# Two logarithm buffers and a new order of work in the first attention, and a counter row written without a queue drain

## What was changed

In the first attention the logarithm tile `work0` becomes two tiles that units use in turn, so the logarithm of a unit waits for the scan of the unit before the last instead of the last. TensorE issues a slot's score first, then the transposition and the sum over values (before: sum, transposition, score). ScalarE takes the logarithm ahead of the exponent, and for stick-breaking units it also takes over two copies out of PSUM from VectorE: the output's and the transposed probabilities'. In block two VectorE writes the zeros of the bias tile, in an earlier slot of its own, and GpSimd waits on that and writes the row of places with no drain ahead of it. The second attention keeps one logarithm tile.

```diff
--- before.py
+++ after.py
@@ -1124,7 +1124,7 @@
             p.kT, p.qT = (sb_kT, mla_kT), (sb_qT, mla_qT)
             p.shared = shared
             p.s_ps, p.t_ps, p.o_ps, p.k_ps, p.q_ps = s_ps, t_ps, o_ps, k_ps, q_ps
-            p.work0, p.work1, p.probs, p.probsT = (scratch[:, i * p.n_max:(i + 1) * p.n_max] for i in range(4))
+            p.work1, p.probs, p.probsT, *p.work0 = (scratch[:, at:at + p.n_max] for at in range(0, scratch.shape[-1], p.n_max))
             return p
 
         peak, total, recip = sb("peak", [P, 2]), sb("total", [P, 2]), sb("recip", [P, 2])
@@ -1215,9 +1215,9 @@
             kind, h, tb, n = unit_of(p, u)
             if kind:
                 return
-            s, o = p.s_ps[u % len(p.s_ps)][:, 0:n], p.work0[:, 0:n]
+            s, o = p.s_ps[u % len(p.s_ps)][:, 0:n], p.work0[u % len(p.work0)][:, 0:n]
             act.wait_ge(scored, u + 1)
-            after(act, ready_for_exp, u)
+            after(act, ready_for_exp, u - len(p.work0) + 1)
             nc.scalar.activation(o, s, ACT.Abs)
             act.drain()
             nc.scalar.activation(o, o, ACT.Exp, scale=-1.0)
@@ -1233,11 +1233,11 @@
                 nc.vector.tensor_reduce(peak[:, u % 2:u % 2 + 1], s, AX, ALU.max, negate=True).then_inc(ready_for_exp, 1)
                 return
             dve.wait_ge(logged, u // UNITS * (UNITS // 2) + u % UNITS + 1)
-            nc.vector.scalar_tensor_tensor(out=p.work0[:, 0:n], in0=s, scalar=0.0, in1=p.work0[:, 0:n], op0=ALU.max,
-                                           op1=ALU.add)
+            work0 = p.work0[u % len(p.work0)][:, 0:n]
+            nc.vector.scalar_tensor_tensor(out=work0, in0=s, scalar=0.0, in1=work0, op0=ALU.max, op1=ALU.add)
             dve.drain()
             after(dve, probs_ready, u)
-            nc.vector.tensor_tensor_scan(p.work1[:, 0:n][:, ::-1], ones[:, 0:n], p.work0[:, 0:n][:, ::-1], 0.0,
+            nc.vector.tensor_tensor_scan(p.work1[:, 0:n][:, ::-1], ones[:, 0:n], work0[:, ::-1], 0.0,
                                          ALU.mult, ALU.add)
             dve.drain()
             nc.vector.tensor_tensor(p.work1[:, 0:n], s, p.work1[:, 0:n], ALU.subtract).then_inc(ready_for_exp, 1)
@@ -1297,7 +1297,8 @@
         att_a = att_places(0, 2, (0, 1, 2, 3, 4, 5, 6, 7),
                            [a_pads[:, i * GT:(i + 1) * GT] for i in range(2)], [view(W_Q + i * GT, GT) for i in range(2)],
                            [a_pads[:, 512 + i * GT:512 + (i + 1) * GT] for i in range(2)], [view(W_Q + 512 + i * GT, GT) for i in range(2)],
-                           psum[0:2], psum[2], psum[3][:, 0:HD], psum[4], psum[5], view(DIAG, 1024), False)
+                           psum[0:2], psum[2], psum[3][:, 0:HD], psum[4], psum[5], view(DIAG, 1280), False)
+        assert DIAG + 1280 <= SC
         att_b = att_places(1, 4, (0, 1, 2, 3, 4, 5, 6, 7),
                            [view(Q_UP, 512)], [view(Q_UP + 512, 512)], [view(Q_UP + 1024, GT)], [view(Q_UP + 1280, GT)],
                            psum[4:5], psum[5], psum[7][:, GT:GT + HD], psum[5], psum[7], hT_flat[:, 2048:4096], True)
@@ -1310,12 +1311,12 @@
             for slot in A_SLOTS:
                 if slot in (0, 4, 8, 12):
                     turn_keys(pe, slot // 4)
+                if (u := due(att_a, slot, 0)) is not None:
+                    score(att_a, pe, u)
+                if (u := due(att_a, slot, 4)) is not None:
+                    turn_probs(att_a, pe, u)
                 if (u := due(att_a, slot, 6)) is not None:
                     sum_values(att_a, pe, u)
-                if (u := due(att_a, slot, 4)) is not None:
-                    turn_probs(att_a, pe, u)
-                if (u := due(att_a, slot, 0)) is not None:
-                    score(att_a, pe, u)
                 if (head := head_due(att_a, slot, 3)) is not None:
                     turn_q(att_a, pe, head)
                     turn_k(att_a, pe, head)
@@ -1324,10 +1325,14 @@
             for slot in A_SLOTS:
                 if slot in (1, 5, 9, 13):
                     copy_keys(act, slot // 4)
+                if (u := due(att_a, slot, 1)) is not None:
+                    log_one_plus(att_a, act, u)
+                if (u := due(att_a, slot, 7)) is not None and not unit_of(att_a, u)[0]:
+                    store_out(att_a, act, nc.scalar.copy, u)
                 if (u := due(att_a, slot, 3)) is not None:
                     exponents(att_a, act, u)
-                if (u := due(att_a, slot, 1)) is not None:
-                    log_one_plus(att_a, act, u)
+                if (u := due(att_a, slot, 5)) is not None and not unit_of(att_a, u)[0]:
+                    copy_probs(att_a, act, nc.scalar.copy, u)
                 if slot == 2:
                     square_k(act)
                 if slot in (3, 7):
@@ -1337,9 +1342,9 @@
 
         def att_a_dve(dve):
             for slot in A_SLOTS:
-                if (u := due(att_a, slot, 7)) is not None:
+                if (u := due(att_a, slot, 7)) is not None and unit_of(att_a, u)[0]:
                     store_out(att_a, dve, nc.vector.tensor_copy, u)
-                if (u := due(att_a, slot, 5)) is not None:
+                if (u := due(att_a, slot, 5)) is not None and unit_of(att_a, u)[0]:
                     copy_probs(att_a, dve, nc.vector.tensor_copy, u)
                 if (u := due(att_a, slot, 2)) is not None:
                     before_exp(att_a, dve, u)
@@ -1678,7 +1683,7 @@
         def place_w_g(act, t):
             n = TILES_2[t][1]
             act.wait_ge(w_2_loaded[0], w_2_count(t))
-            act.wait_ge(gates_zeroed, 1)
+            act.wait_ge(gates_zeroed, 2)
             for at, to, w in ((0, NG + MF, ML_H), (ML_H, MF, ML_H)) if t == 0 else ((0, 0, FOX_H),):
                 ins = nc.scalar.copy(w_g_a[:, :, to:to + w], loaded_2(t)[:, :, n + at:n + at + w])
             ins.then_inc(w_g_placed, 1)
@@ -2159,7 +2164,7 @@
                 if t < 8:
                     nc.scalar.copy(proj2_dst(0, t)[:, 1, :], in2_bank(t, 1)[:, 0:TILES_2[t][1]]).then_inc(in2_copied, 1)
                 else:
-                    act.wait_ge(gates_zeroed, 2)
+                    act.wait_ge(gates_zeroed, 3)
                     conv_load(act, 0, t - 8, psum[t - 3])
                     act.wait_ge(g2_pre, 1)
                     act.drain().then_inc(in2_copied, 1)
@@ -2215,7 +2220,9 @@
             if slot == R0 + 6:
                 rms_scale(dve, 0, 1)
             if slot == I0 + 6:
+                dve.wait_ge(q_copied, 2 * PH + 2)
                 dve.wait_ge(sc_summed, 2 * PH + 2)
+                nc.vector.memset(gate_of[0].bias, 0.0).then_inc(gates_zeroed, 1)
                 nc.vector.memset(w_g_a, 0.0).then_inc(gates_zeroed, 1)
             if slot == I0 + 7 * KD:
                 dve.wait_ge(sc_copied, 2 * PH + 2)
@@ -2472,10 +2479,7 @@
                 for i in range(STEPS + 1):
                     for j in range(PK):
                         if i == 2 * PH + 5 and j == 0:
-                            pool.wait_ge(q_copied, 2 * PH + 2)
-                            pool.wait_ge(sc_summed, 2 * PH + 2)
-                            nc.gpsimd.memset(gate_of[0].bias, 0.0)
-                            pool.drain()
+                            pool.wait_ge(gates_zeroed, 1)
                             nc.gpsimd.iota(gate_of[0].bias[0:SM_H, :], [[1, GT]], base=0, channel_multiplier=0,
                                            allow_small_or_imprecise_dtypes=True).then_inc(places_ready, 1)
                         if i < STEPS:
@@ -2611,7 +2615,7 @@
                         tb = 2 + slot - BE
                         act.wait_ge(stored, 2 * UNITS)
                         for s, c0 in enumerate((0, SB_W)):
-                            nc.scalar.activation(att_b.work0[:, 0:512], rows[:, tb, c0:c0 + 512], ACT.Square,
+                            nc.scalar.activation(att_b.work0[0][:, 0:512], rows[:, tb, c0:c0 + 512], ACT.Square,
                                                  accum_out=stat[:, s, tb:tb + 1]).then_inc(b_squared, 1)
                             act.drain()
                     if slot == BE + 2:
```

## What the kernel has to compute

```python
def stick_breaking_attention(q, k, v):          # per block of 128 queries
    z = einsum('bhqd,bshd->bhqs', qi, k) * d ** -0.5
    log_fail = where(strict, log_sigmoid(-z), 0.0)
    later = cumsum(log_fail, axis=3, reverse=True) - log_fail
    a = where(strict, exp(log_sigmoid(z) + later), 0.0)
    return einsum('bhqs,bshd->bqhd', a, v)

def peer_ffn(h, w_q, sub_keys, u, v):           # 16 experts per head of each token
    ...
    pre = einsum('td,thkd->thk', xt, u[idx])    # u, v: 16384 x 1024, rows gathered by idx
    coef = g * gelu(pre)
    return einsum('thk,thkd->td', coef, v[idx])
```

## The kernel as it stood

| what | value |
|---|---|
| time, median of 3 executions (lowest to highest) | 2467.27 us (2464.48 to 2481.36) |
| the profiled execution's own time, and its span | 2455.87 us, 2454.1 us |
| busy share of the span: TensorE, VectorE, ScalarE, GpSimd | 84%, 70%, 25%, 43% |
| indirect gathers (software queue q0) | 536.94 MB |

### One profiled run, no edit

One profiled execution on the slowest core, in us unless ns is written; L12 is line 12 of the kernel. 1 busy time (PEld: TensorE's weight loads), 2 busy tenths in 40 slices (PEclk: granted clock), 3 DMA queues, 4 the chain that ended last, 5 costly groups with the idle time before them and its releaser, 6 DMA issues. The chain is left out here.

```text
span 2454.1 us, 25484 instructions
## 1 busy us (share of the span) xinstructions
PE 2066.6 (84%) x7721; PEld 1310.3 (53%) x7721; DVE 1708.7 (70%) x3536; ACT 610.0 (25%) x1435; POOL 1045.3 (43%) x1086
## 2 busy tenths in 40 slices
PE   7986879898767776877888967786888898999999
PEld 6954555554333343434543433333336875788887
DVE  7757487777877866777766888787857574544464
ACT  2134333442222221123112132232211332110121
POOL 0000056666666767676665766666770000000000
PEclk9986889998998988988999998988998998999999
DMA  7652079999999999999999999999994302233222
GB/s 256 247 193 82 18 262 337 368 373 366 365 362 410 368 361 401 406 394 386 376 404 350 403 409 361 366 358 368 388 372 160 135 22 69 79 92 103 68 90 98
DMA packets 260633, 676.44 MB, mean 276 GB/s; under 512 B 19501, under 2 KB 107938, under 8 KB 260514
## 3 DMA queue, kind: packets, MB, share of 16 engines
q0 software_dynamic: 147456, 536.94, 57.4%
q1 hardware_dynamic: 113058, 138.07, 16.8%
HBM read 672.81 MB, written 2.10 MB: 275 GB/s over the span
## 5 line engine op out<-in xcount | busy, mean ns | idle before, releaser
L2513 PE MATMUL bank<-arena 128*128 128x512 f32 x1568 | 826.5, 663 | 184.4 <-DMA arena<-in_peer_v,arena 99.7
L2734 DVE SCALAR_TENSOR_TENSOR arena<-arena,h_ps 128x1024 f32<-128x1024 f32 x512 | 612.6, 1217 | 156.2 <-DMA arena<-in_peer_u,arena 118.8
L2467 POOL DMA_INDIRECT arena<-in_peer_v,arena x512 | 512.5, 1001 | 302.1 <-issue 135.6
L2467 POOL DMA_INDIRECT arena<-in_peer_u,arena x512 | 516.3, 1008 | 230.6 <-issue 144.3
L2513 PEld LDWEIGHTS bank<-arena 128*128 128x128 f32 x1568 | 308.4, 210 | 543.8 <-issue 380.5
L2748 DVE SCALAR_TENSOR_TENSOR x<-arena,x 128x1024 f32<-128x1024 f32 x120 | 154.3, 1286 | 41.9 <-DMA arena<-in_peer_v,arena 26.6
L2594 ACT ACTIVATE arena<-ident,arena 128x128 f32<-128x128 f32 x392 | 138.4, 393 | 82.8 <-issue 35.3
L142 DVE CAST parts<-arena 128x2048 fp32r<-128x2048 f32 (+5 forms) x61 | 67.5, 1106 | 102.2 <-DMA arena<-in_w_gate_up 74.7
L1548 PE MATMUL bank<-hT,arena 128*128 128x256 f32 (+1 forms) x576 | 124.2, 369 | 10.9 <-issue 6.7
L144 DVE TENSOR_TENSOR parts<-arena,parts 128x2048 fp32r<-128x2048 f32 (+5 forms) x61 | 125.2, 2053 | 4.9 <-issue 0.4
L1548 PEld LDWEIGHTS bank<-hT,arena 128*128 128x128 f32 x576 | 104.0, 199 | 39.5 <-issue 23.4
(11 more groups left out here) (478 smaller groups left out, 3248.8 us busy)
## 6 DMA issues: line engine op xcount, KB each, us to landing
arena<-in_w_ada SPq DMA_DIRECT2D x12, 2048.0 KB, 11.4
arena<-in_w_gate_up SPq DMA_DIRECT2D x44, 512.0 KB, 5.0
arena<-in_w_in SPq DMA_DIRECT2D x14, 1536.0 KB, 7.2
arena<-in_peer_w_q SPq DMA_DIRECT2D x16, 1024.0 KB, 8.0
arena<-in_w_down SPq DMA_DIRECT2D x22, 512.0 KB, 3.5
arena<-in_peer_u,arena POOLq DMA_INDIRECT x512
arena<-in_peer_v,arena POOLq DMA_INDIRECT x512
arena<-in_w_in SPq DMA_DIRECT2D x7, 1024.0 KB
```

The costliest lines, as they stand in the source:

```text
L2467: nc.gpsimd.indirect_dma_start(out=row, out_offset=None, in_=a[table][0], in_offset=bass.IndirectOffsetOnAxis(ap=expert[:, s % TB, j:j + 1 ...
L2513: ins = nc.tensor.matmul(psum[half][:, :], diag[:, m % R, :], row[:, half * 512:(half + 1) * 512], start=(s % PH == 0 and j == 0), stop=(s ...
L2734: nc.vector.scalar_tensor_tensor(out=u_ring[:, n % R, :], in0=u_ring[:, n % R, :], scalar=1.0, in1=h_ps[:, :], op0=ALU.mult, op1=ALU.mult, ...
```

## On the chip

New time over old: 1.005, so close to no change.

The changed kernel takes 2473.66 us (median), against 2462.43 us for the kernel before, measured beside it: ratio 1.005, 95% interval 1.0035 to 1.0065. It is slower by 11.2 us by the medians, 12.3 us by the ratio (0.005 x 2462.43), and 8.6 to 16.0 us by the interval; 2453 us were forecast.

A forecast was written before the change was run, and what follows sets the result against it. The first attention, bound by a VectorE-ScalarE loop, and then gathers at the DMA engines' limit were taken to set the end. 8 + 6.4 = 14.4 us off 2467.3 gave 2453 us, range 2439 to 2465 us.

The forecast's parts named there:

- the softmax units change little: First attention, softmax units: claimed to be hardly affected by the change, with no size in us given.
- everything in the sum: Whole kernel: 8 us from the first attention plus 6.4 us from the expert gathers, 14.4 us won in all.
- The stick-breaking units: First attention, 15 steps of 3.5 us: two logarithm tiles and copies handed to ScalarE win 8 us net.
- VectorE's wait for the next logarithm: First attention: VectorE sits idle 0.83 us; two tiles remove about 0.8 us a unit, 12 us at most.
- The row of places: Expert gathers, 1305 to 1315 us: without GpSimd's drain the queue no longer runs dry, winning about 6.4 us.
- The path to the end: First attention, then gathers at the DMA engines' limit: both set the end, so a hole is not made up later.
- The way to a slower kernel: First attention: ScalarE becomes slowest, 4.2 us a unit instead of 3.5, costing 10.5 us and ending at 2471 us.

## Afterwards

### Why the prediction was wrong

**The main cause.** The 16 softmax units of the first attention doubled, from 23.5 to 47.1 us, because TensorE's new order (score, transposition, sum) closed a loop. The score waits for the last exponent, because it writes into the one of two score banks that this exponent reads; the sum over values of an older unit, which would have been ready, now stands behind that score; VectorE's store needs the sum; and the next exponent needs the store, since the sums of the softmax have only two columns. One unit then takes 3.1 us (47.1 / 15) through three engines in turn, ScalarE, TensorE and VectorE, instead of about 1.6 (23.5 / 15). With this order put alone into the kernel before, the softmax units took 48.0 us and the time rose by 1.2% (interval 0.85 to 1.55%). With the old order restored for the softmax units alone, in the changed kernel, they took 22.4 us and the time fell to 0.9936 of before. With the new order kept and four columns for the sums, so that an exponent no longer waits for the store of two units ago, they took 24.9 us, at 0.9953 of before.

**The step that failed** is the statement that the softmax units change little. The prediction gave no reason for it: it priced the second logarithm tile, the copies and the drain, and TensorE's new order stands nowhere in its sum. The order of three calls on one engine was worth +23.6 us in that stretch, more than the 14.4 us of everything in the sum.

**The stick-breaking units** were forecast to win 8 us net, and they won 52.5 - 45.1 = 7.4 us, but that is in part luck. The forecast took VectorE's wait for the next logarithm, 0.83 us in one unit, for 12 us in 15 steps, and had two logarithm tiles take most of it out. In the kernel before this wait comes in only 8 of 16 units, 7.5 us in all, and in the changed kernel it is still 5.9 us. What nearly went instead is the wait of ScalarE's exponent for VectorE, from 26.5 to 2.4 us. The new order of TensorE gave nothing by itself: with it alone in the kernel before, the stretch stayed at 52.5 us and that wait at 26.5. How the 7.4 us divide between the two tiles, the copies moved to ScalarE and ScalarE's own new order was not tried, nor whether the two tiles win anything.

**The row of places** was forecast to win 6.4 us, the transfer time lost while GpSimd's drain let the queue of gathers run dry. With that part alone the DMA share stayed at 1.02 or above, and the kernel took 0.9954 of the time before, 6.9 to 16.1 us less. The mechanism held, and the size is at least about that.

**The path to the end** was read rightly: the first attention delays the expert gathers, and these the end. So it also carried the loss: the first gather began at 334.2 instead of 315.6 us, 18.6 us later; less 6.4 us this is 12.2 us, and 8.6 to 16.0 us were measured. Had the softmax units kept their 23.5 us, a gain of the size forecast (14.4 us) would have come: the changed kernel with their old order gained 0.0064 x 2479.76 = 15.9 us (9.9 to 21.6).

**The way to a slower kernel** that the prediction named, ScalarE becoming the slowest engine of the attention with the copies in its strict order, gave a time near the measured one (2471 us), but by a mechanism that did not occur: ScalarE was busy 5.70 of 10 us in the stick-breaking units, where VectorE was busy 8.44, and these units became quicker; in the softmax units it was busy only 2.30.

**The clock** was a part of the price, not its origin. In the closed loop the granted clock was 0.50, the 1.2 GHz level, with TensorE pausing up to 1.4 us before a score; with the old order for the softmax units it was 1.00 there, and also with the new order and four columns for the sums. TensorE's part of a unit, from the score's start to the sum's end, took 1.83 us in the slow loop and 1.38 us at the full clock (in the kernel with four columns) for one size of unit, and 2.05 and 1.26 us for the other. An estimate from these: (0.45 + 0.79) / 2 = 0.62 us a unit, some 9 us of the 23.6 over 15 steps; by this estimate the rest is the waiting in the loop. No run took the two apart. The Trainium skill, TensorE: Matmul & The Clock Gate, section "A second HAM failure mode: psum-queue depth-cycling", describes a kernel whose frequent short idle times between groups of matmuls made the clock swing between its two levels. The trace agrees in that short pauses went with the low level here, with the difference that it did not swing to and fro but stayed at 0.50 from 240 to 290 us.

### What to carry to other kernels

In a software pipeline, price a new order of an engine's instructions by its waits: for each instruction that moves forward, ask what it waits for, what ready work now stands behind it, and whether that work feeds the thing it waits for; if so, the pipeline has become a loop, and its step is the sum of the stages. Do this for every kind of unit that shares the schedule, since an order that left one kind as it was doubled the other. Where the loop closes through a small buffer, another copy of that buffer opens it: two more columns of 128 numbers won back here nearly all that the order had lost (24.9 us, against 47.1 in the loop and 23.5 before).

### What the runs showed of the hardware

A small operation of GpSimd's own (writing the row of places, 0.34 us) could be issued in the middle of a stream of indirect DMAs with no visible pause in the transfers (DMA share 1.02 and above), while a drain ahead of it held GpSimd for 16.3 us and cost 6.4 us of transfer time (DMA shares of 0.19 and 0.53 over 5 us each). And the granted clock of TensorE stayed at 0.50 in every window from 240 to 290 us of the closed loop, where TensorE paused about 0.5 and 1.3 us by turns ahead of the scores, so a waiting loop can cost twice, once by the wait and once by the slower matmuls.
